# The dilated layer's values, projected with tokens over partitions

## The edit

The order of the weight columns is changed on the host: a pair's three slabs now are query and key of group 0 and query of group 1, then key of group 1 and query and key of group 2, then the three value tiles side by side, 384 columns for each input tile. TensorE does six tiles as before, and then four blocks of 128 tokens: the input is the weight operand and 384 columns of `w_hi` or `w_lo` stream. All four parts of the value slab are taken in the first block, with the slots 18 to 21 after every second input tile of it, and given back in the fourth. The blocks lie in the two banks of the scores; ScalarE copies each straight to `d_v`. `d_vt`, its copies, the transposes and their copies are gone. Its place in `tables` now holds a second buffer for the query and key of group 1. The sums of group 1 move from slot 18 to slot 16.

```diff
-            for t in range(9):
+            for t in range(6):
...
+            e.slab.next()
+            ps = []
+            for b in range(NB):
+                s = e.give(e.S, e.sc)
+                out, tokens = e.S.bank[s][:, 0:3 * P], slice(b * P, (b + 1) * P)
+                for kt in range(KT):
+                    if b == 0 and kt % 2 == 0:
+                        ps.append(e.take(part, e.part))
+                    p, w = ps[kt // 2], slice(kt % 2 * 3 * P, (kt % 2 + 1) * 3 * P)
+                    mm = pe.matmul(out, x_hi[:, kt, tokens], w_hi[p][:, w], start=kt == 0, stop=False)
...
+                    pe.matmul(out, x_lo[:, kt, tokens], w_hi[p][:, w], start=False, stop=False)
+                    mm = pe.matmul(out, x_hi[:, kt, tokens], w_lo[p][:, w], start=False, stop=kt == KT - 1)
+                    if b == NB - 1 and kt in (1, 3, 5):
+                        mm.then_inc(part.free[p], 1)
...
+                    if b == 0 and kt % 2 == 1:
+                        between(18 + kt // 2)
+            e.owed = ps[-1]
+            between(26)
...
+            def value_blocks():
...
+                    for b in range(NB):
+                        s = e.take(e.S, e.sc)
+                        x = act.activation(d_v[:, :, b, :], e.S.bank[s][:, 0:3 * P].rearrange("p (g d) -> p g d", g=3),
+                                           ACT.Copy)
+                        if b == NB - 1:
+                            x.then_inc(v_ready, 1)
+                        act.drain().then_inc(e.S.free[s], 1)
```

More of the change, by code:

```diff
@@ L1951, in two_blocks @@
         d_qk = [[[cut(work, 8192 + 1024 * par + S * x, S) for x in range(2)],
-                 *([cut(work, 10240 + 1024 * (g - 1) + S * x, S) for x in range(2)] for g in (1, 2))] for par in range(2)]
+                 [cut(work, 10240 + S * x, S) if par == 0 else cut(tables, N_DILATED + S * (1 + x), S) for x in range(2)],
+                 [cut(work, 11264 + S * x, S) for x in range(2)]] for par in range(2)]
         d_p = [cut(work, 12288, 2, 768), cut(work, 13824, 2, 768), cut(keep, 0, 2, 768)]
@@ L2005, in values @@
                 mm.then_inc(pv_done, 1)
[L2007 to L2012, removed]
             def sums():
@@ L2119, in swap_in @@
                     act_swap_in(e, d_sq[x], x == 1)
-            def value_tile(g):
+            def value_blocks():
+                if attending:
+                    e.sc.pos += 3 + 16
                 if project:
[L2123 to L2130, removed]
+                    e.sc.pos += 2
+                    for b in range(NB):
[5 more added lines that the diff above has]
+                        act.drain().then_inc(e.S.free[s], 1)
+                    e.sc.pos += 1
             def exp(u):
@@ L2171, in act_dilated @@
             out_tile(5)
+            swap_in(1, 0)
+            turned(1, 0)
             exp(2)
-            turned(1, 0)
             out_tile(6)
             out_part(1)
-            swap_in(1, 0)
+            turned(1, 1)
             w_hi_part(7)
-            turned(1, 1)
             turned(1, 2)
+            swap_in(1, 1)
+            turned(2, 0)
             exp(3)
-            turned(2, 0)
-            swap_in(1, 1)
             w_hi_part(8)
@@ L2199, in act_dilated @@
                 e.seat(pv_done).pos += 3
+            value_blocks()
             if not project:
                 return
-            values_turned(0)
             act_table(e, ACT.Sqrt)
-            swap_in(2, 1)
-            values_turned(1)
             w_hi_part(12)
             w_hi_part(13)
-            value_tile(2)
             act.wait_ge(cols_kept, e.nth(cols_kept))
             act.activation(root, root, ACT.Sqrt, scale=1.0 / HALF, bias=small[:, 120:121]).then_inc(rooted, 1)
+            act.drain()
             act_table(e, ACT.Exp)
@@ L2321, in dve_dilated @@
             out_tile(4, 5)
+            rope(1, 0)
             weigh(2)
@@ L2639, in pe_run @@
             pe_dilated(e, 0, attending=False, following=True)
-            with repeat(pe, PAIRS // 2 - 1, [*e.rates(slab=6, acc=18, sc=44, tp=32, squared=6, v_ready=6, parts_ready=2,
+            with repeat(pe, PAIRS // 2 - 1, [*e.rates(slab=6, acc=12, sc=52, tp=26, squared=6, v_ready=2, parts_ready=2,
                                                       roots_turned=2,
@@ L2868, in act_run @@
             act_dilated(e, first=True)
-            with repeat(act, PAIRS // 2 - 1, [*e.rates(slab=6, acc=18, tp=32, maxed=8, pv_done=24, cols_kept=6),
+            with repeat(act, PAIRS // 2 - 1, [*e.rates(slab=6, acc=12, sc=52, tp=26, maxed=8, pv_done=24, cols_kept=6),
                                               (e.halves, 12), (e.part, 24), (e.out, 2)]) as n:
@@ L3148, in dve_run @@
             dve_dilated(e, 0, first=True, attending=False)
-            with repeat(dve, PAIRS // 2 - 1, [*e.rates(slab=6, acc=18, sc=44, rooted=2, exped=8, copied=24, dve_step=28,
+            with repeat(dve, PAIRS // 2 - 1, [*e.rates(slab=6, acc=12, sc=52, rooted=2, exped=8, copied=24, dve_step=28,
                                                        w_hi_ready=24), (e.halves, 12), (e.part, 24)]):
```

44 lines of the change are left out of this document (21 added, 23 removed).

## The computation

```python
qkv = (u @ w_qkv).reshape(b, s, N_DIL, 3, N_HEADS, HEAD_DIM)
for g in range(N_DIL):
    q = rope(rms_norm(qkv[:, :, g, 0], q_gain[g]))
    k = rope(rms_norm(qkv[:, :, g, 1], k_gain[g]))
    o, lse = dilated_attention(q, k, qkv[:, :, g, 2], DIL_WINDOWS[g], DIL_RATES[g])
w = softmax(stack(lses)); o = sum(w * outs)
```

## Baseline

| | before |
|---|---|
| median of 3 runs | 3819.65 us |
| the profiled execution | 3818.83 us, of which the span is 3817.0 us |
| PE busy | 3641.2 us (95%) x19260 |
| DVE busy | 1911.6 us (50%) x3886 |
| ACT busy | 1423.2 us (37%) x2522 |
| chain that ended last | PE 84%; DVE 8%; issue 3%; ACT 3% |
| mean granted TensorE clock | 0.977 |

### Profiler output for the unedited kernel

The page is one execution under the profiler, slowest core; times in us unless marked ns, Lnnn a source line. Parts: engine busy times, 40 slices in busy tenths (PEclk is TensorE's granted clock), DMA queues, the critical chain, the costliest instruction groups (busy, mean ns, idle before and its releaser), DMA issues.

```text
span 3817.0 us, 49898 instructions
## 1 busy us (share of the span) xinstructions
PE 3641.2 (95%) x19260; PEld 2943.6 (77%) x19260; DVE 1911.6 (50%) x3886; ACT 1423.2 (37%) x2522; POOL 107.3 (3%) x183
## 2 busy tenths in 40 slices
PE   7989999999999999999999989999899998889999
PEld 6779956788887888777777768888788886678887
DVE  6756735555455545455555544333433345764332
ACT  3251212432233222455656543223332234863222
POOL 0000000010001000000000000000000000000000
PEclk9989999999998999999999989999899999999999
DMA  6200025235543554211111112222223221012222
GB/s 242 94 1 1 1 104 222 94 117 181 179 173 117 180 191 147 71 68 62 50 51 51 71 54 91 88 108 89 90 83 108 80 75 45 2 45 83 88 94 77
DMA packets 47157, 359.74 MB, mean 94 GB/s; under 512 B 5216, under 2 KB 5600, under 8 KB 28128
## 3 DMA queue, kind: packets, MB, share of 16 engines
q1 hardware_dynamic: 23472, 269.31, 19.3%
q0 software_dynamic: 23472, 87.50, 6.8%
HBM read 354.69 MB, written 2.10 MB: 93 GB/s over the span
## 4 chain that ended last, share of the span: by engine, by line
PE 84%; DVE 8%; issue 3%; ACT 3%; DVEq 1%; DMA 0%; PEld 0%; ACTq 0%; PEldq 0%; POOL 0%; SPq 0%; POOLq 0%
PE bank L843 22%; PE bank L849 21%; PE bank L848 21%; PE bank L1677 5%; PE bank L805 2%; PE bank L2003 1%; PE bank L982 1%; PE bank L2020 1%; PE bank L1991 1%; PE bank L2476 1%; PE bank L2443 1%; PE bank L1979 1%; DVE w_lo_sb L1278 1%; PE bank L823 1%; PE bank L2465 1%
## 5 line engine op out<-in xcount | busy, mean ns | idle before, releaser
L843 PE MATMUL bank<-x_hi_sb,w_hi_sb 128*128 128x512 f32 x2872 | 1147.2, 399 | 49.8 <-DVE w_lo_sb L1278 15.2
L849 PE MATMUL bank<-x_hi_sb,w_lo_sb 128*128 128x512 f32 x2872 | 1124.9, 392 | 0.0
L848 PE MATMUL bank<-x_lo_sb,w_hi_sb 128*128 128x512 f32 x2872 | 1124.6, 392 | 0.0
L843 PEld LDWEIGHTS bank<-x_hi_sb,w_hi_sb 128*128 128x128 f32 x2872 | 542.2, 189 | 197.9 <-issue 62.1
L1101 ACT ACTIVATE w_hi_sb<-slab_sb 128x1024 fp32r<-128x1024 f32 (+2 forms) x547 | 498.8, 936 | 508.6 <-PE bank L843 321.1
L1278 DVE TENSOR_TENSOR w_lo_sb<-slab_sb,w_hi_sb 128x1024 fp32r<-128x1024 f32 (+2 forms) x547 | 571.2, 1076 | 182.5 <-ACT w_hi_sb L1101 167.2
L849 PEld LDWEIGHTS bank<-x_hi_sb,w_lo_sb 128*128 128x128 f32 x2872 | 542.2, 189 | 117.0
L848 PEld LDWEIGHTS bank<-x_lo_sb,w_hi_sb 128*128 128x128 f32 x2872 | 542.9, 189 | 106.6
L1444 DVE TENSOR_TENSOR hid_sb<-silu_gate_sb,bank 128x512 f32<-128x512 f32 x110 | 75.6, 687 | 602.4 <-PE bank L849 602.4
L843 PE MATMUL bank<-hid_hi_sb,w_hi_sb 128*128 128x512 f32 x880 | 342.8, 390 | 0.0
L849 PE MATMUL bank<-hid_hi_sb,w_lo_sb 128*128 128x512 f32 x880 | 342.6, 389 | 0.0
(11 more groups left out here) (360 smaller groups left out, 3837.7 us busy)
## 6 DMA issues: line engine op xcount, KB each, us to landing
slab_sb<-weights SPq DMA_DIRECT2D x79, 2048.0 KB, 7.9
keep_sb<-ada POOLq DMA_DIRECT2D x133, 512.0 KB, 4.5
slab_sb<-weights SPq DMA_DIRECT2D x44, 1536.0 KB, 6.5
slab_sb<-weights SPq DMA_DIRECT2D x20, 1280.0 KB, 6.0
tables_sb<-ada POOLq DMA_DIRECT2D x14, 512.0 KB, 6.6
work_sb<-ada POOLq DMA_DIRECT2D x13, 512.0 KB, 7.6
h_sb<-x SPq DMA_DIRECT2D x4, 512.0 KB, 6.4
out<-h_sb SPq DMA_DIRECT2D x8, 256.0 KB, 2.0
```

What stands on the lines that cost most here:

```text
L843: mm = pe.matmul(out, w_hi[p][:, w], hi, start=first, stop=False)
L848: pe.matmul(out, w_hi[p][:, w], lo, start=False, stop=False)
L849: return pe.matmul(out, w_lo[p][:, w], hi, start=False, stop=last)
```

## On the chip

Slower: a run takes 0.72% more time than it did.

| | before | after |
|---|---|---|
| median | 3818.96 us (4 runs, 3817.64 to 3820.21) | 3845.72 us (4 runs, 3844.43 to 3846.93) |
| span of the profiled execution | 3817.0 us | 3844.1 us |
| PE busy | 3641.2 us | 3646.9 us |
| mean granted TensorE clock | 0.977 | 0.972 |

The kernel is slower: after over before is 1.0072, with a 95% interval of 1.006 to 1.0084, or 26.8 us. The forecast was slower, 3839 us with a range of 3817 to 3850.

What follows compares the result with a forecast made beforehand. TensorE's queue, busy 95% of the span, was taken as the bound. Terms -10.6 - 7.0 + 1.9 + 14.0 + 4.8 + 11.0 + 0.4 = +14.5 us, plus 5 for the clock, gave 3839 us, range 3817 to 3850.

Steps and rivals of the forecast that it cites:

- What the change takes away: Dilated layer's pairs: value turns and a late input part removed, less a small cost for 384-column matmuls; -15.7 us.
- -10.6: Three turns of values dropped from each pair, 24 in all at 0.44 us each; -10.6 us.
- The wait for part 7: Sixth tile, third input tile: part made ahead of a VectorE rotation, removing 1.0 us in seven pairs; -7.0 us.
- The +1.9: TensorE's value products: 96 matmuls of 384 columns replace 72 of 512 in each pair; +1.9 us in all.
- The first block: First value block: TensorE waits for late parts, 2.0 us in seven pairs (+14.0) and +4.8 us in the first.
- The wait at a pair's end: Parts 12 and 13 come behind the last copy and table load: 2.2 us at five pair ends, +11.0 us.
- The two ends where the loop goes back: TensorE already stands there for its own instructions, so both waits run at once; +0.4 us together.
- The clock: TensorE's pauses at seven pair ends and in the first pair bring three more falls to half clock; +5 us.
- Rival 3: The clock falls at every one of the eight places, +26.5 us, 3846 us; chance 0.12.
- Rival 1: Parts keep ahead in the first value blocks, so those waits fall away; 3818 us, not slower; chance 0.14.
- rival 2: No wait shows in the first value blocks or at the pair ends; -15.7 us, 3804 us; chance 0.06.
- Rival 4: Pair ends: the table switch also pays a drain, +8.8 us on the forecast, 3848 us; chance 0.02.

Runs made afterwards that it cites:

- both edits: Changed kernel with parts 12 and 13 ahead of the fourth block's copy, and group 2's query swap and its rotation behind parts 9 to 11; 3798.65 us.
- the edit of the swap: Changed kernel with the swap of group 2's query behind parts 9 to 11 on ScalarE, its rotation likewise on VectorE; 3824.0 us.
- TensorE busy in the wait: Changed kernel with five calls issuing matmuls without use behind the sums at the end of each projecting pair; 3837.2 us.
- the first run: Changed kernel with the table load and the next pair's parts 12 and 13 ahead of the fourth value block's copy on ScalarE; 3818.8 us.

## Review

### Why the prediction was right, and where it was not

- **What the change takes away.** -10.6 - 7.0 + 1.9 = -15.7 us forecast; -17.8 measured, by the kernel with both edits. The wait for part 7 alone measured -7.1 where -7.0 stood. A 384-column matmul is 0.175 us, the value taken between the earlier trace rows. The +1.9 has a slip: it takes 0.23 us for a 512-column matmul where the earlier trace rows give 0.227, and with that the term is +3.7 and the sum -13.9.
- **The first block.** 2.0 us in each pair and 4.8 in the first. The three waits were forecast at 0.3, 0.65 and 0.85 and are 0.21, 0.71 and 0.47; with the slower restart behind each, a pair without the edit of the swap takes 82.88 us and with it 80.88, which is 2.0. The first pair waits 2.58 and 1.66 us. All together 20.1 by the medians, 18.8 forecast.
- **The wait at a pair's end.** 2.2 us, and 2.22 in the row. The pair grows by 2.5 without a fall (85.4 with TensorE busy in the wait, 82.9 in the first run); the first products behind a pause are slower.
- **The two ends where the loop goes back.** +0.4 us together were forecast; the differences of 2.2 to the 2.00 and 1.66 of the earlier trace rows make 0.7. Without a fall such a pair takes 86.9 us with the wait (the run with TensorE busy in it) and 84.7 without it (the first run), 2.2 more each, so this term missed by 4.0. The two waits do run at once, but VectorE is then late in the norms' turn, where it stands for 2.2 us for its own instructions. In that run the first product comes 0.9 and 1.2 us later behind the sums than in the first run, and 0.9 us are TensorE's wait for VectorE; 0.2 to 0.3 us of each stay open. The changed kernel's own pairs are as long, 86.8 and 86.9, with a fall in the place of that second wait, so wait and clock can't be told apart in them.
- **The clock.** This is the step that failed most: "Two falls in three would be four more than now; I take three, +5 us". The number of falls was drawn from three rows, two of which fell, and the length of each was taken from the shorter. It fell at all eight places, for 6.8 us at six. From the pair lengths that is 12.1 us in five pairs and about 2.7 in the first, less the 1.7 that the stretch in the kernel before cost it (86.6 in place of 85.3 us, with a pause 0.3 shorter): 13 us and not 5. The price of a short fall, 1.7 us, was near; 1.4 and 1.7 are measured. Rival 3 is what happened, with the chance of 0.12 that it had, and its 3846 us is the time measured. That closeness is in part luck: its seven more falls were counted at 1.7 us each, while six cost 2.1 to 2.8 and two nothing, and it left out the 4.0 us of the loop's ends.
- **The rivals.** Rival 1 falls with the L2100 line; rival 2 with both lines. Rival 4, the drain that the Trainium skill, "ScalarE: Activation LUTs", section "What ACT_TABLE_LOAD costs", adds behind a switch of tables: here `w_hi` starts 1.40 us after the load's start (1715.17 to 1716.57), so no drain was added, as the earlier trace rows had it.

The 8 us of clock and 4 at the loop's ends make more than the 7 us that the forecast was short; what the change takes away came out 2.1 us larger, the profiled execution after the change was 3.7 us faster ahead of the layer, and smaller terms take the rest.

What the Trainium skill says in "TensorE: Matmul & The Clock Gate", section "HAM oscillation — how this bites in real kernels", that a loop with a pause in each turn can start each turn at half clock, is what this layer does: 0.54 behind the pair end at 1718.4, and half clock for 3.4 or 6.8 us behind each of the seven. The prediction cited it and then gave the time that follows from it 0.12.

### What to carry to other kernels

A step that makes a wait must be priced with what the engine's clock does behind it: here a pause of 2.2 us at the end of each pair cost 2.5 us by itself and, at five of the seven, as much again in clock, and it can be tried by giving the engine idle matmuls. When work is regrouped on the engine that sets the pace, look at what its new order asks of the helpers in the first part of the new group, and move their lists so that these parts come ahead of anything that isn't asked for yet. A few lines moved on ScalarE and VectorE turned 27 us lost into 18 gained, of which 7 can be had in the kernel before by moving one line.

### What the runs showed of the hardware

- Pauses of TensorE right behind the sums (16 matmuls of two columns, 1.7 us), counted at the seven pair ends in one profiled execution of each kernel: of 2.2 to 2.4 us, half clock followed or had begun 21 times of 21; of 1.5 to 2.0 us, at the ends where the loop goes back, 7 of 10; of 1.0 to 1.1 us, 2 of 5. Where idle matmuls stood between the sums and the pause it followed 2 of 5 pauses of 1.0 to 1.1 us and neither of the two of 1.5 and 1.7. Each stretch lasted 3.4 or 6.8 us. I had expected the long ones to be rare.
- That the low work of the sums has to come first isn't shown. In the first pair of the changed kernel the pauses of 2.58 and 1.66 us stand between value products and not behind sums, and in all three traces with these pauses half clock began in the second of them.
- Half clock for 6.8 us costs 2.1 to 2.8 us of the path in the changed kernel, not 3.4, since 0.7 to 1.9 us of it lie in the pause; 3.4 us cost 1.4 to 1.7, and nothing where the engine would have had to wait for a late helper anyway.
- The time of one kernel moves with its granted clock from run to run, 2.8 us for each 0.001, over 17 us in ten runs. A span of one profiled execution can lie 9 us off the median, as in the first experiment, and a difference of that size is to be read from the medians.
